# Gate products spread one per attention step, gates through tanh, and an activation placed ahead of a weight split

### Which function is being tuned?

```python
proj = einsum("bsd,dn->bsn", x, w_in)          # q_a k_a v_a q_b k_b v_b g
o_a = chunked_relbias_attention(q_a, k_a, v_a, rel_bias)       # 8 heads of 64
o_b = differential_attention(qb, kb, v_b, lam, lam_init, subln_g)  # 4 heads, two score maps each
gates = sigmoid(g + b_gate); g_a, g_b = split(gates, 2)
merged = g_a * (o_a @ w_branch_a) + g_b * (o_b @ w_branch_b)
mix = merged @ w_out
x = layer_norm(ALPHA * x + mix, ...)           # then a feed-forward part and a second norm
```

### What does the change do?

Four edits in the second block, one in both feed-forward parts of the first block:

1. The products of the gates stand one in each step from 12 to 25 (`gate2_at`), the last two at the end as before. On PE the product follows the scores.
2. ACT and DVE evacuate the product of step i - 1 in step i. On DVE the order of a step is now: maximum of step i, evacuation of the product of step i - 1, the combination of the two score maps of step i - 1 (`mix2`, before part of `softmax2(i)`), the split. On ACT: exponentials, the split's cast, the gate of step i - 1, the copy of the transposed weights.
3. The gate is tanh(x / 2 + b / 2) in place of sigmoid(x + b). The bias is halved once on DVE early in the program; sigmoid is half of one plus that tanh, so the merge computes (gate + 1) * product, and half of the sum is taken at the cast to `mh` (an activation with scale 0.5) and in the subtraction to `ml`.
4. In the first block's feed-forward parts, for block 0 alone, the split asked for by the second half unit stands behind Silu on ACT and behind the multiplication on DVE.

```diff
+        gate2_at, c = {}, 0
         for i in range(n2 + 3):
-            if i >= na:
-                gate2_before[i].append(c)
-                c += 1
-            if na <= i < na + 3:
-                gate2_after[i].append(c)
+            if 12 <= i < n2 + 2:
+                gate2_at[i] = c
                 c += 1
...
     (PE)
-                for c in gate2_before[i]:
-                    gates_b(c)
+                if i in gate2_at:
+                    gates_b(gate2_at[i])
                 if 2 <= i < n2 + 2:
                     weights_T2(i - 2)
-                for c in gate2_after[i]:
-                    gates_b(c)
...
     (ACT, and the same on DVE, feed-forward)
-                        for hf in range(2):
-                            split_ahead(("gu", f, b, hf))
+                        split_ahead(("gu", f, b, 0))
                         if b == 0:
                             act.wait_ge(sig["rstd_done"], 2 + j + 1)
+                        else:
+                            split_ahead(("gu", f, b, 1))
...
+                        if b == 0:
+                            split_ahead(("gu", f, b, 1))
...
     (ACT, gates)
                 act.wait_ge(sig["gate2_read"], c + 1)
-                fn(gT[:, c, :], gT[:, c, :], ACT.Sigmoid, bias=v_("bgate", c)).then_inc(sig["gate2_sig"], 1)
+                if c == 0:
+                    act.wait_ge(sig["bias_halved"], 1)
+                fn(gT[:, c, :], gT[:, c, :], ACT.Tanh, bias=v_("bgate", c), scale=0.5).then_inc(sig["gate2_sig"], 1)
...
+                if i in gate2_at:
+                    split_ahead(("gates2", gate2_at[i] // 2))
+                if i - 1 in gate2_at:
+                    gates_b(gate2_at[i - 1])
...
     (DVE)
+                if i - 1 in gate2_at:
+                    gates_b(gate2_at[i - 1])
+                if na < i <= n2:
+                    mix2(i - 1)
                 if i < na:
                     next(between, None)
-                for c in gate2_before[i] + gate2_after[i]:
-                    gates_b(c)
+                if i in gate2_at:
+                    split_ahead(("gates2", gate2_at[i] // 2))
...
     (merge: ACT, then DVE)
-                    act.copy(mh[:, c, :], work[:, j, 0:S]).then_inc(sig["mh_round"], 1)
+                    fn(mh[:, c, :], work[:, j, 0:S], ACT.Copy, scale=0.5).then_inc(sig["mh_round"], 1)
-                tt(ml[:, c, :], work[:, c % 4, 0:S], mh[:, c, :].bitcast(F32), ALU.subtract).then_inc(sig["mg_ready"], 1)
+                stt(ml[:, c, :], work[:, c % 4, 0:S], 0.5, mh[:, c, :].bitcast(F32), ALU.mult,
+                    ALU.subtract).then_inc(sig["mg_ready"], 1)
-                    tt(fa, gT[:, c, :], banks[bank][:, 0:S], ALU.mult)
+                    stt(fa, gT[:, c, :], 1.0, banks[bank][:, 0:S], ALU.add, ALU.mult)
```

More of the change, by code:

```diff
@@ L68 @@
 NCST = _at
+HALVED = (("bgate", 2 * KD),)
 class Steps:
@@ L96 @@
     "zero_pad", "xb_made", "tap0", "conv", "ch_made", "xc_ready", "gelu", "gates_done", "sig_r", "sig_i", "gated",
-    "lam_log", "decay", "exps", "sq_in", "sqrts", "scanned", "made", "p_round", "p_ready",
+    "lam_log", "decay", "bias_halved", "exps", "sq_in", "sqrts", "scanned", "made", "p_round", "p_ready",
     "gate_up", "act_gate", "h_made", "h_turned", "h_round", "h_split",
@@ L427, in gate2_bank @@
             return (7, 2, 3)[c % 3] if c < 6 else (7, 0, 1)[c % 3]
-        gate2_before, gate2_after, c = {}, {}, 0
+        gate2_at, c = {}, 0
         for i in range(n2 + 3):
-            gate2_before[i], gate2_after[i] = [], []
-            if i >= na:
-                gate2_before[i].append(c)
-                c += 1
-            if na <= i < na + 3:
-                gate2_after[i].append(c)
+            if 12 <= i < n2 + 2:
+                gate2_at[i] = c
                 c += 1
@@ L1663, in scalar_program @@
             for c in gate2_end:
+                split_ahead(("gates2", c // 2))
                 gates_b(c)
@@ L1899, in vector_program @@
                     ts(cc[:, 0, :], cc[:, 3, :], -8.0, None, ALU.mult).then_inc(sig["decay"], 1)
+                    for name, n_ in HALVED:
+                        bias = vec[:, VEC[name]:VEC[name] + n_]
+                        m = ts(bias, bias, 0.5, None, ALU.mult)
+                    m.then_inc(sig["bias_halved"], 1)
                 elif (kind, n) == ("x", 4):
@@ L2331, in gates_b @@
                 u8, j = c // 2, c % 2
-                split_ahead(("gates2", u8))
                 if j == 0:
@@ L2354, in softmax2, with mix2 @@
                                       negate=True).then_inc(sig["nmax2"], 1)
+            def mix2(i):
+                kind, h, t = steps2[i]
+                nk, pp, c0 = P * (t + 1), pb2[i % NB2], HA + 2 * h
                 dve.wait_ge(sig["probs2"], na + 2 * (i - na) + 2)
@@ L2427, in vector_program @@
                         dve.wait_ge(sig["mg_ready"], c - 3)
-                    tt(fa, gT[:, c, :], banks[bank][:, 0:S], ALU.mult)
-                    k = own.step(tt(fb, gT[:, KD + c, :], banks[bank][:, S:2 * S], ALU.mult))
+                    stt(fa, gT[:, c, :], 1.0, banks[bank][:, 0:S], ALU.add, ALU.mult)
+                    k = own.step(stt(fb, gT[:, KD + c, :], 1.0, banks[bank][:, S:2 * S], ALU.add, ALU.mult))
                     dve.wait_ge(own.sem, k)
```

3 lines of the change are left out of this document (removed).

### What does the profiler show before the change?

One profiled execution on the slowest core, in us unless ns is written; L12 is line 12 of the kernel. 1 busy time (PEld: TensorE's weight loads), 2 busy tenths in 40 slices (PEclk: granted clock), 3 DMA queues, 4 the chain that ended last, 5 costly groups with the idle time before them and its releaser, 6 DMA issues.

```text
span 1182.9 us, 15719 instructions
## 1 busy us (share of the span) xinstructions
PE 1113.3 (94%) x6382; PEld 965.1 (82%) x6382; DVE 711.1 (60%) x938; ACT 590.9 (50%) x834; POOL 29.2 (2%) x42
## 2 busy tenths in 40 slices
PE   5998799999999999998999999999998897999996
PEld 5997578888888888776788888897787886999995
DVE  5768655444558764775565555576564577555555
ACT  6688654443456452653544444544477343444441
POOL 0110010000000000000100000000000101000000
PEclk9999899999999998999999999999898898999998
DMA  9444455556545664001575565463333453665530
GB/s 295 129 128 142 143 185 178 178 178 213 179 141 155 187 217 143 1 1 38 162 253 181 174 213 180 142 220 135 108 109 108 142 184 137 192 197 185 174 140 36
DMA packets 128488, 183.53 MB, mean 155 GB/s; under 512 B 8688, under 2 KB 101040, under 8 KB 128288
## 3 DMA queue, kind: packets, MB, share of 16 engines
q1 hardware_dynamic: 126896, 178.08, 46.2%
q0 software_dynamic: 1232, 4.08, 1.2%
q10 hardware_dynamic: 288, 0.36, 0.1%
HBM read 181.45 MB, written 1.05 MB: 154 GB/s over the span
## 4 chain that ended last, share of the span: by engine, by line
PE 81%; DVE 9%; ACT 6%; issue 3%; DMA 1%; POOL 0%; POOLq 0%; SPq 0%; ACTq 0%; DVEq 0%
PE bank L538 77%; PE bank L541 4%; DVE wlo L1693 3%; ACT whi L1203 2%; ACT L1192 1%; DVE xres L1699 1%; DMA raw<-in_a_w_in 1%; ACT work L1192 1%; DVE rr L1871 1%; ACT pb L1192 0%; DVE ii L1693 0%; DVE gT L1693 0%; DVE bn L2453 0%; DVE work L1693 0%; ACT xc L1192 0%
## 5 line engine op out<-in xcount | busy, mean ns | idle before, releaser
L1693 DVE TENSOR_TENSOR wlo<-raw,whi 128x2048 fp32r<-128x2048 f32 (+2 forms) x173 | 391.5, 2268 | 163.7 <-ACT whi L1203 162.6
L1203 ACT CAST whi<-raw 128x2048 fp32r<-128x2048 f32 (+2 forms) x173 | 326.2, 1893 | 90.1 <-PE bank L538 89.6
L538 PE MATMUL bank<-whi,xth 128*128 128x512 f32 (+1 forms) x512 | 202.4, 399 | 6.5 <-DVE work L1699 3.9
L538 PE MATMUL bank<-xth,whi 128*128 128x256 f32 x704 | 205.4, 292 | 0.9 <-issue 0.8
L538 PE MATMUL bank<-xtl,whi 128*128 128x256 f32 x704 | 203.3, 289 | 0.0
L538 PE MATMUL bank<-xth,wlo 128*128 128x256 f32 x704 | 203.0, 288 | 0.0
L538 PE MATMUL bank<-wlo,xth 128*128 128x512 f32 (+1 forms) x512 | 197.6, 390 | 0.0
L538 PEld LDWEIGHTS bank<-xth,whi 128*128 128x128 f32 x704 | 139.4, 198 | 2.2 <-issue 1.6
L538 PE MATMUL bank<-whi,xtl 128*128 128x512 f32 (+1 forms) x512 | 139.9, 391 | 0.0
L538 PEld LDWEIGHTS bank<-xtl,whi 128*128 128x128 f32 x704 | 139.3, 198 | 0.6
L538 PEld LDWEIGHTS bank<-xth,wlo 128*128 128x128 f32 x704 | 139.1, 198 | 0.0
(11 more groups left out here) (249 smaller groups left out, 1347.1 us busy)
## 6 DMA issues: line engine op xcount, KB each, us to landing
raw<-in_ffn_w_gu SPq DMA_DIRECT2D x88, 512.0 KB, 5.0
raw<-in_w_ff SPq DMA_DIRECT2D x32, 1024.0 KB, 5.2
raw<-in_ffn_w_down SPq DMA_DIRECT2D x22, 1024.0 KB, 5.0
raw<-in_w_in SPq DMA_DIRECT2D x20, 1024.0 KB, 5.1
raw<-in_a_w_in SPq DMA_DIRECT2D x12, 1024.0 KB, 7.4
raw<-in_a_w_out SPq DMA_DIRECT2D x6, 1024.0 KB, 4.9
raw<-in_kv_w SPq DMA_DIRECT2D x6, 1024.0 KB, 5.3
raw<-in_b_w_q SPq DMA_DIRECT2D x6, 1024.0 KB, 6.2
```

The lines of the kernel that those rows point to most:

```text
L538: return pe.matmul(out_, lhs, rhs, start=start, stop=stop, skip_group_check=True)
L1203: act.copy(whi[u % N_SPLIT][0:np_, 0:n], raw[u % N_RAW][0:np_, 0:n]).then_inc(sig["rounded"], 1)
L1693: return dve.tensor_tensor(out_, x, y, op)
```

### How fast was the old version?

| | |
|---|---|
| median of 3 runs | 1181.76 us (1181.57 to 1182.69) |
| profiled execution | 1184.72 us, its span 1182.9 us |
| busy share of the span | PE 94%, PEld 82%, DVE 60%, ACT 50%, POOL 2% |
| attention loop of the second block | from 798 to 919 us of the span |
| of it, the steps from 12 on | from 846 us |
| table loads on ACT | 36, 1283 ns each |
| mean granted TensorE clock | 0.97 |

### What did the forecast say?

PE was taken as the bound, starved in the attention steps by a chain through ACT and DVE. Attention 12.7 plus openings 5.6 less bias 0.1 gave 18.2 us gained: 1163.5 us, range 1160 to 1170.5.

### Faster or slower?

New time over old: 0.9853, so faster.

The changed kernel takes 1165.05 us (median of 4 runs, 1163.56 to 1165.14) against 1181.99 us for the kernel before beside it (1181.57 to 1182.69): ratio 0.9853, 95% interval 0.9833 to 0.9873, so 16.9 us faster. Its profiled execution took 1165.14 us (span 1163.3), 19.6 us less than that of before.

What follows compares the result with a forecast made beforehand.

Steps and rivals of the forecast that it cites:

- The attention steps: Second block, scores 12 to values 22: PE fed in every step, stage about 57 us, values of step 22 12.7 us earlier.
- The wait of 0.3 us for the first product's bank: Start of the attention stage: PE's first gate product waits 0.3 us until the last keys are evacuated.
- the 0.4 us at step 20: PE waits 0.4 us at step 20, because DVE also divides the first attention's output in step 18.
- 2.95 + 1.3: Steps 19 to 23 on PE: one gate product of 2.95 us plus an estimated 1.3 us for the step's other work.
- This counts the table loads at nothing of their own: Attention steps: 15 of 36 loads go, 19.2 us of ACT, not counted separately since PE bounds the fed steps.
- The slack of 0.45 us: Even attention steps: DVE's subtraction is hidden, exponentials ending at 7.75 us against PE's need at 8.2.
- the first rival: Attention steps keep a wait each, 0.6 us in six steps, and the clock falls once or twice: 1170 us; chance 20%.
- The end of the attention output: From values 22 to the end of the output, an unshortened chain of DVE, ACT and POOL: 10.0 us kept.
- The openings: First block's feed-forward openings: two PE waits of 1.96 us go, plus 1.7 us of clock, together 5.6 us.
- The merge: Merge with fused steps on DVE: up to 1.9 us more work, covered by 2.4 us of room, nothing on the path.
- the 0.07 us per fused step: Merge on DVE: twenty-four steps priced 0.07 us longer each, from 484 ns against 415, 1.7 us in all.
- The sum: Whole kernel: 18.2 us gained, 1166.5 against the profiled execution, 1163.5 against the median 3 us below it.

Runs made afterwards that it cites:

- e6: Changed kernel with its first gate product in step 14 instead of 12, steps 12 and 13 empty, four products behind the loop: 1162.57 us.
- e5: Changed kernel with each gate product's evacuation (DVE) and gate (ACT) put back into its own step: 1163.86 us.
- e12: Changed kernel with only DVE's combination of the two maps put back into its own step: 1166.53 us.
- e9: Kernel before with tanh and one product per step from 12 to 25; evacuation, gate and combination stay in their own step, openings as before: 1172.02 us.
- e8: Changed kernel with DVE and ACT reordered behind the loop: last evacuations ahead of the next weight unit's subtraction, sums of squares before scalings: 1158.18 us.
- e2: Kernel before with the feed-forward openings' edit alone: 1177.24 us.
- e10: Kernel before with one gate product per step from 12 to 25 and nothing else, Sigmoid kept: 1184.90 us.
- e4: Changed kernel with Sigmoid kept instead of tanh, so only the order of products and evacuations and the openings are new: 1171.16 us.

### Why the prediction came out right

**The attention steps.** Forecast 12.7 us, measured 13.54. The mechanism is the one described: PE is fed in every step, and the stage is its own work. The sizes that were off lay on the safe side: I had 57.0 us for the stage and it took 56.15. The wait of 0.3 us for the first product's bank came as forecast; the 0.4 us at step 20 did not, since the maxima (871.09) and both exponentials behind them ended just before the scores of step 20 at 872.61; and the steps from 19 on take 4.1 to 4.3 us from scores to scores, not 2.95 + 1.3 each.

What the prediction did not see is what before lost in those steps. It argued from waits; its own sum, made from products at full clock, took in 7.94 us of clock without naming them. Nor did it say how its parts depend on each other: the 6.14 us of waits that went with tanh alone, the nothing that the places give with Sigmoid, and the 4.4 us of the stage when nothing is put a step later, which the traces lose again behind the loop. In the new order steps 12 and 13, whose lack of a product it held against the kernel before, need none: e6 leaves them empty and loses nothing. "This counts the table loads at nothing of their own" was right for the fed steps only once they are gone: with them in the new order, the stage takes 63.99 us.

The Trainium skill (ScalarE: Activation LUTs, "What ACT_TABLE_LOAD costs") gives about 1283 ns for a load and about 1380 ns for a drain at every switch. The load agrees (1283 ns); the drain no row here shows, since in the earlier trace rows the load starts 0.10 us behind the exponential and the gate 0.05 us behind its load.

**The slack of 0.45 us** in a step with a subtraction was as thin as the first rival said. It held in the changed kernel; at step 20 it broke by 0.53 us in e5, with one evacuation of 0.42 us ahead of the maxima, by 0.37 in e12 and by 0.92 in e9. The rival named signals and DVE's queue; what these runs show is the queue.

**The end of the attention output.** Forecast 10.0 us behind values 22, measured 9.35 (895.72 to 904.38 + 0.69). I said that the two products behind those values cover less than the chain, and kept the 10.0. The chain itself is a little shorter, though the evacuation put a step later stands in it (e9, without that, has 7.87), and PE's wait of 2.32 us for the last two evacuations, which the prediction did not speak of, stands in both traces; e8 shows what it and the wait for the output were worth together.

**The openings.** Forecast 5.6 us: two waits of 1.96, both gone, and 1.7 of clock, also gone (1.00 in the window that had 0.72). Up to scores 12 the traces differ by 6.38 us, and e2's time is 4.5 to 5.2 us lower; the 0.8 us that the traces have above the 5.6 stay open.

**The merge.** Forecast nothing on the path, which holds; the 0.07 us per fused step that I priced were not there at all (414 ns against 415, and 421 for the steps to `ml`). The Trainium skill's rule weighed in the prediction (Vector Engine (DVE) Microarchitecture Reference, "Points that are easy to get wrong", half throughput for two non-bf16 sources in SBUF) would have made the steps to `ml` about twice as long; the measured 421 ns, against 420 for the plain subtraction before, decide against it here.

**The sum.** It was to be 18.2 us and is 19.6 between the two profiled executions, 16.9 between the medians. The step that failed is the last: I took 3 us off because the profiled execution of before lay that far above its median, as if that of the changed kernel would too; it lay on its median (1165.14 and 1165.05). Less that, the forecast would have been 1166.5. That 1163.5 lies within 1.6 us of the measured median is in part luck: 3 us too much taken off, 1.4 us too little gain. The last stretch, 1.31 us longer than before, was not in the sum either: PE is busy 206.60 us there against 205.28. In all the runs it takes 212.9 to 213.1 or 214.1 to 214.3 us, and no edit parts the two (e12 has the shorter, e5 the longer).

### What carries over to other kernels?

Price a starved stage in two parts, idle time and busy time above that at full clock; the second was nearly half here and no list of waits shows it. Put work that waits for another engine a step later, but test the pieces together and follow the gain to the end: here either of two was enough, both left in place cost the stage 4.4 us, and up to the last product the traces were equally long all the same. At the end of a loop, order an engine's queue by who waits for each piece: 7 us lay there in the order of a subtraction, a square, two norms and three evacuations.

### What did the hardware show unasked?

The granted clock over the stage was 0.88 before and 0.92 with the loads gone; with a product in every step it was 1.00 with tanh, 0.95 (e10) and 0.97 (e4) with Sigmoid, and with tanh it was 1.00 as well with steps 12 and 13 empty. Fused steps with a constant cost the same 0.41 to 0.42 us as plain ones at 128x256, with one source in PSUM (`work`) or both in SBUF (`ml`).
